# Straight clamps and strided transposes in the expert loop of a hybrid decoder layer

### Which function is being tuned?

```python
def expert_block(args):
    xe, e = args
    gu = xe @ w_up[e] + b_up[e]                       # xe: rows of this expert, 1024 wide
    gate = jnp.minimum(gu[:, :D_FF], SWIGLU_LIMIT)    # limit 7.0
    up = jnp.clip(gu[:, D_FF:], -SWIGLU_LIMIT, SWIGLU_LIMIT)
    act = (up + 1.0) * gate * jax.nn.sigmoid(SWIGLU_ALPHA * gate)
    return act @ w_down[e] + b_down[e]
```

### Which lines change?

The clamps write `gu` straight, in the order of the bank. Each of the four transposes reads every fourth column of `gu[:, 1]` (columns j, j+4, j+8, ...) in place of 128 columns that lie together. The multiply-add, the sigmoid and the multiply stay as they are and work on the unpermuted tile.

```diff
                 pe.wait_ge(sems["act_ok"], w)
                 for j in range(4):
-                    last = turn(bank[2][:, j * P:(j + 1) * P], gu[:, 1, j * P:(j + 1) * P], P)
+                    last = turn(bank[2][:, j * P:(j + 1) * P], gu[:, 1].rearrange("p (m k) -> p k m", k=4)[:, j, :], P)
                 last.then_inc(sems["p_at"], 1)
...
                 v.wait_ge(sems["p_up"], i * 2 + at)
-                v.tensor_scalar(by_rows(gu[:, 0]), by_cols(bank[0][:]), 7.0, None, ALU.min).then_inc(sems["gu_ok"], 1)
-                v.tensor_scalar(by_rows(gu[:, 1]), by_cols(bank[1][:]), 7.0, -7.0, ALU.min, ALU.max).then_inc(sems["gu_cl"], 1)
+                v.tensor_scalar(gu[:, 0], bank[0][:], 7.0, None, ALU.min).then_inc(sems["gu_ok"], 1)
+                v.tensor_scalar(gu[:, 1], bank[1][:], 7.0, -7.0, ALU.min, ALU.max).then_inc(sems["gu_cl"], 1)
```

### What does the profiler show before the change?

One profiled execution on the slowest core, in us unless ns is written; L12 is line 12 of the kernel. 1 busy time (PEld: TensorE's weight loads), 2 busy tenths in 40 slices (PEclk: granted clock), 3 DMA queues, 4 the chain that ended last, 5 costly groups with the idle time before them and its releaser, 6 DMA issues.

```text
span 1309.5 us, 15471 instructions
## 1 busy us (share of the span) xinstructions
PE 1230.8 (94%) x6160; PEld 606.4 (46%) x6160; DVE 397.2 (30%) x793; ACT 223.1 (17%) x459; POOL 72.1 (6%) x113
## 2 busy tenths in 40 slices
PE   5999999889799999999999999999999999999997
PEld 3777897766534334343434334343434334343433
DVE  2586873534421312212121322212121322212123
ACT  2144333402001111111101111111101111111102
POOL 5010103122200000000000000000000000000000
PEclk9999998879799999999999999999999999999999
DMA  9323010247499999999999999999999999999990
GB/s 269 99 97 126 7 65 1 90 160 272 146 393 431 418 422 425 428 427 429 427 428 426 429 427 429 426 425 422 427 429 429 427 427 426 424 427 423 430 406 37
DMA packets 49670, 434.16 MB, mean 332 GB/s; under 512 B 7166, under 2 KB 13642, under 8 KB 25068
## 3 DMA queue, kind: packets, MB, share of 16 engines
q1 hardware_dynamic: 48508, 430.11, 79.5%
q0 software_dynamic: 1136, 3.71, 1.1%
HBM read 428.91 MB, written 4.88 MB: 331 GB/s over the span
## 4 chain that ended last, share of the span: by engine, by line
PE 82%; DVE 13%; issue 2%; ACT 1%; POOL 1%; DMA 0%; DVEq 0%; SPq 0%; ACTq 0%; POOLq 0%
PE bank L877 34%; PE bank L895 17%; PE bank L860 5%; PE bank L904 4%; PE bank L529 4%; PE bank L621 3%; PE bank L868 3%; PE bank L811 3%; DVE xb L1355 3%; PE bank L477 3%; DVE xb L1356 2%; DVE xb L1359 2%; DVE xb L1362 1%; PE bank L641 1%; PE bank L678 1%
## 5 line engine op out<-in xcount | busy, mean ns | idle before, releaser
L877 PE MATMUL bank<-ring,xb 128*64 128x512 f32 x2048 | 447.9, 595 | 0.0
L877 PEld LDWEIGHTS bank<-ring,xb 128*64 128x64 f32 x2048 | 144.5, 137 | 299.7 <-issue 299.7
L1355 DVE TENSOR_SCALAR xb<-bank 128x512 f32<-128x512 f32 x32 | 33.4, 1045 | 716.5 <-PE bank L877 716.5
L895 PE MATMUL bank<-ring,zg 128*64 128x512 f32 x1024 | 226.8, 595 | 0.0
L895 PEld LDWEIGHTS bank<-ring,zg 128*64 128x64 f32 x1024 | 70.7, 137 | 143.2 <-issue 141.3
L904 PEld LDWEIGHTS bank<-zg,ob 128*128 128x128 f32 x816 | 95.5, 195 | 13.3 <-issue 13.3
L860 PE MATMUL bank<-xb,bT 128*128 128x512 f32 (+1 forms) x204 | 98.4, 611 | 2.6 <-ACT xb L1616 1.4
L904 PE MATMUL bank<-zg,ob 128*128 128x128 f32 x816 | 100.1, 280 | 0.0
L1608 ACT ACTIVATE zg<-xb 128x512 f32<-128x512 f32 x32 | 20.2, 631 | 457.4 <-DVE xb L1355 457.4
L529 PE MATMUL bank<-hT,ring 128*128 128x288 f32 x320 | 81.0, 414 | 0.0
L1372 DVE TENSOR_TENSOR qkv<-qkv,bank 128x512 f32<-128x512 f32 (+1 forms) x102 | 68.1, 681 | 33.9 <-PE bank L860 33.9
(11 more groups left out here) (346 smaller groups left out, 874.0 us busy)
## 6 DMA issues: line engine op xcount, KB each, us to landing
ring<-in_w_up SPq DMA_DIRECT2D x128, 2048.0 KB, 13.1
ring<-in_w_down SPq DMA_DIRECT2D x64, 2048.0 KB, 10.1
ring<-in_w_in SPq DMA_DIRECT2D x7, 2048.0 KB, 8.5
ring<-in_w_out SPq DMA_DIRECT2D x2, 2048.0 KB, 7.8
ring<-in_state_gdn SPq DMA_DIRECT2D x4, 512.0 KB, 10.1
out<-ring POOLq DMA_DIRECT2D x1, 2048.0 KB, 12.1
xb<-in_x_prompt SPq DMA_DIRECT2D x1, 1024.0 KB, 5.4
sls<-in_state_gla SPq DMA_DIRECT2D x4, 256.0 KB, 7.0
```

Of the source, the lines that this page charges most:

```text
L877: last = pe.matmul(bank[g][CAP * h:CAP * (h + 1), :], xeT[:, k, q * CAP:(q + 1) * CAP], w[:, kk, g, h, :], start=False, stop=k == KT - 1, ...
L895: last = pe.matmul(bank[3][CAP * h:CAP * (h + 1), :], aT[:, k, CAP * (u - 4):CAP * (u - 3)], w[:, k, h, :], start=u == 4 and k == 0, stop= ...
L1355: v.tensor_scalar(by_rows(gu[:, 0]), by_cols(bank[0][:]), 7.0, None, ALU.min).then_inc(sems["gu_ok"], 1)
```

### How fast was the old version?

| what | value |
|---|---|
| time before, median of 3 (lowest to highest) | 1313.98 us (1308.88 to 1314.22) |
| the profiled execution's own time; its span | 1311.19 us; 1309.5 us |
| PE busy | 1230.8 us, 94% of the span |
| DVE busy | 397.2 us, 30% |
| ACT busy | 223.1 us, 17% |
| DMA moved | 434.16 MB, mean 332 GB/s |
| chain that ended last | PE 82%, DVE 13%, issue 2% |
| L1355 and L1356 (the clamps) | 32 times each |
| PE waiting at L477 for DVE's L1362, in the loop | 29.1 us in 32 waits, longest 1.1 us |

### Faster or slower?

Change in run time: -1.5%.

| | before | after |
|---|---|---|
| time, median (lowest to highest), us | 1314.1 (1308.88 to 1316.74) | 1292.99 (1291.15 to 1298.83) |
| ratio, 95% interval | | 0.9852 (0.9808 to 0.9896) |
| profiled execution's own time; span, us | 1311.19; 1309.5 | 1291.97; 1290.2 |
| first ring refill issued at, us of the span | 356.77 | 352.42 |
| from there to the last up refills (15 pairs of experts), us | 884.32 | 869.66 |

The last three rows come from SyncE's timeline. They split the 19.3 us between the two spans: 14.7 us in the expert loop, 0.3 behind it, and 4.35 ahead of it, where the code is the same.

What follows compares the result with a forecast made beforehand. TensorE's chain, with its wait for VectorE in each expert, was taken to set the time. 32 x 0.65 = 21 us saved, cut to about 15 by the weight stream, gave 1299 us, between 1289 and 1309.

Steps and rivals of the forecast that it cites:

- The clamps: Expert loop, VectorE: each straight clamp takes about 0.69 us, saving 0.36 + 0.30 = about 0.65 us per expert.
- All of it counts: Expert loop: 0.65 us fits under TensorE's smallest idle time, 0.71 us, so 32 experts save 21 us.
- The strided weight load costs little: Transposes: weight loads reading with a stride of four elements change little from the straight 147 ns.
- The feared case: Transposes: strided loads cost 0.4 us more each, 1.6 us per expert, giving 1344 us; chance of slower 0.08.
- The stream gives part back: Weight loads: the shorter loop wants 436 GB/s against 426; about 10 us of lag passes before TensorE waits.
- The size of the stream's pace: Weight loads: gain about 10 us with no faster stream, about 16 at 430 GB/s, 21 at 436.
- with one of 430 about 16: Weight loads: a stream of 430 GB/s would leave a gain of about 16 us.
- The end time: Whole kernel: about 15 us gained, 1299 us, between 1289 and 1309; chance of faster 0.77.
- sums of 10, 16 and 21 us: Whole kernel: gains with no faster weight stream, with one of 430 GB/s, and with one of 436.

### Why was the prediction right, and what it missed by?

The main cause of the measured gain is the shorter VectorE work between the up matmuls and the transposes of each expert: written straight, the two clamps take 0.67 us less on the chain. Late in the loop the weight stream cuts that gain off. The kernel went from 1314.1 to 1292.99 us in one series and from 1311.6 to 1296.08 us in another. The expert loop itself got 14.7 to 14.9 us shorter (884.32 to 869.66 and 869.44 us over 15 pairs of experts). 1299 us was predicted, 15 us less than before.

- **The clamps.** The prediction took 0.36 and 0.30 us off the chain by pricing each straight clamp like a straight copy out of PSUM, 0.69 us. The trace has 0.36 and 0.31: the clamps on the chain fell from 1.05 and 0.92 us to 0.69 and 0.61. Only the first term follows from the price, though. 0.92 - 0.69 is 0.23, which would make 0.59 us per expert and 19 us in all; where 0.30 comes from, the prediction doesn't say. The chain counts less of the second clamp than its duration (1.06 us before, 0.68 after), since VectorE starts it 0.15 us ahead of the end of the first before the change and 0.08 us ahead of it after. The Trainium skill, "SBUF — State Buffer", section "Door 1: The DMA port swizzle", says that accesses to the same 16-byte line run at full bandwidth and that crossing to another line costs. The permuted clamp wrote each element 512 bytes from the one before it, in rounds of four, and its longer time fits that; no run here varied the distance.
- **All of it counts.** The prediction held 0.65 us per expert against TensorE's smallest idle time, 0.71 us, and let it through whole. A pair of experts went from 58.96 to 57.73 us, 0.61 per expert: 0.65 in the half where TensorE scatters (30.08 to 29.43), 0.57 in the half where it gathers (28.88 to 28.31). In the half with the gather TensorE's work and VectorE's now end together, within 0.02 us. A still shorter clamp would bring about 0.1 us there at most, an estimate: a matmul that waits for nothing starts 0.07 us ahead of the recorded end of the last, and the transposes start 0.05 us behind it. In the other half TensorE still waits 0.46 us.
- **The strided weight load costs little.** Right in the whole, but it is not nothing: with the stride alone, a load took 212 ns against 140, and a pair 0.08 us more, all of it in the half with the gather. That accounts for about the whole difference between 0.65 and 0.61 us per expert, and it was left out of the sum. The feared case, several times the load's duration, did not come. With the stride undone and the clamps straight, the loop was only 0.5 us shorter, since the stream then bound sooner, from 931 us on in place of 987.
- **The stream gives part back.** The prediction said that a shorter loop would ask for more than the DMA engines gave, that about 10 us of lag could be used up unseen, and that a load could land up to 26 us after its issue before TensorE waits. All of that is in the trace: the largest time to landing went from 16.0 us to 25.5 us and stopped there. The first stretched pair began at 987 us, and from the pair behind it on each took 58.73 us. With each load cut to half its bytes, late pairs took 57.73 us like the early ones and the loop lost another 3.7 us; the same cut on the kernel before changed nothing (884.30 us). So the stream was no limit before, at a DMA share of 1.00, and became one 0.4% below the old period.
- **The size of the stream's pace** was the loosest term: "with one of 430 about 16". From the prediction's own 426 GB/s and 59.0 us that sum comes to about 18 (10 + 15 x 0.55), and from twelve loads of 2.097 MB against the 58.96 us of a pair to 16 (10 + 15 x 0.43), so it hangs on less than 1 GB/s of rounding. Late in the loop 12 units of 2.097 MB in 58.73 us are 428.5 GB/s. At that pace the sum gives 13.5 us; the loop gained 14.7, as the slack was about 11 us rather than 10 (14.7 - 15 x 0.23 = 11.2). The Trainium skill, "HBM Reference", section "Specifications (TRN2)", has about 425 GB/s for one core streaming alone, bounded by its 16 DMA engines; the trace is a little above it. The kernel before ran at 426.8 GB/s with the DMA share at 1.00 too; why late loads came 0.4% faster was not tried.
- **The end time.** 1299 us was above both medians by 3 and 6 us. Loop and tail together gave 15.0 and 15.1 us in the two profiles, where 15 was taken. That it fits so closely is partly luck: 15 was a choice between sums of 10, 16 and 21 us. The rest is spread from run to run in the part ahead of the loop, whose code is the same: the first refill was issued at 348.7 to 356.8 us in seven profiles, and the two profiles of the kernel with the whole change had it at 352.42 and 356.79. The share of the granted clock follows it: over 120 to 240 us it was 0.94 (a mean, so part of the stretch ran at the lower of the two levels, 1.2 GHz) in the profiles with 356.8, 0.96 or 0.97 with 352.4 to 355.2, and 1.00 with 348.7. At equal mean clock, 0.978, straight lines through the runs of each kernel give 1312.1 us before and 1296.1 after, 16 us apart, an estimate. Why the clock there differs was not tried.

### What carries over to other kernels?

Set a shortened step against the smallest idle time of the engine that sets the pace, in each branch of the loop, and then against the rate at which the next resource can deliver. A transfer engine that is busy all the time is not yet the limit: the time from issue to landing tells how much lag is left, and a growing one tells that the new pace can't be held. A gain bought out of such slack lasts only as long as the loop is short enough: here 1.23 us per pair for the first eleven pairs, 0.54 for the twelfth and 0.23 for the rest.

### What did the runs show of the hardware?

- The 128x128 float32 weight load of these transposes took 212 ns with a stride of 16 bytes against 140 when straight; the four transposes took 0.75 us against 0.66.
- A clamp of 128x512 float32 out of PSUM took 692 ns written straight and 1046 ns written permuted, each of four successive elements 512 bytes from the one before it.
- The stream of 2 MB loads ran at 426 to 428.5 GB/s with a DMA share of 1.00 in both kernels, though in one of them TensorE's pace held it back and in the other it held back TensorE. Neither number told which; the times to landing (median 12.0 and 22.3 us) did. Halving each load's bytes brought landing to 4.6 to 5.3 us, and the DMA share to 0.60 to 0.63 and not to half.
